# Activations held features by tokens from the out projection on, in a two-layer decoder step on eight cores

## The chip, the cores and the metric

The kernel runs on the 8 cores of one Trainium2 chip, one program per core, with no exchange between the cores. The metric is the device time in microseconds of the slowest core. The profile comes from one further execution, and its rows are those of its slowest core, core 7.

## What is computed

One inference step of a two-layer trunk with model width 1024, for 512 prompt tokens and 8 sampled tokens. The whole weight set is needed once. Cut to what matters here:

```
def half_ffn(x, g, w_gate, w_up, w_down):          # inner width 2816
    h = rms_norm(x, g)
    return x + 0.5 * ((silu(h @ w_gate) * (h @ w_up)) @ w_down)

# layer 0:  x = half_ffn(x);  x = x + concat(o_a, o_b) @ w_out_ab;  x = half_ffn(x)
# layer 1:  x = half_ffn(x);  x = x + c_mixer(rms_norm(x));         x = half_ffn(x)
# y = rms_norm(x)

def c_mixer(h, buf, w_in, w_conv, w_out):
    bg, cg, u = split(h @ w_in, 3)
    ext = concat([buf, cg * u])
    y = w_conv[0]*ext[0:L] + w_conv[1]*ext[1:1+L] + w_conv[2]*ext[2:2+L]
    return (bg * y) @ w_out, ext[L:]
```

o_a is a latent attention (prompt and paged cache), o_b a gated linear recurrence. Everything is fp32.

## The kernel before, in words

Precision comes from splitting each fp32 operand into a rounded part of type fp32r (hi) and a rest (lo). A product is hi x hi + hi x lo + lo x hi, three matmuls in one PSUM accumulation.

The first FFN and the projections of the first mixer handle all 516 token columns on every core. From the first out projection on, each core keeps only its own window of W = 67 tokens: 64 of the prompt, 2 before them that the convolution needs, and one sampled token. This tail is where the change lies. It holds three FFNs (no = 1, 2, 3), the convolution mixer, and the norms between them.

In the tail the activations lie tokens by features. `x_tok` is [67, 1024]. A matmul holds 67 token columns of `x_hi` or `x_lo` (128 features by 67 tokens) as its loaded operand and streams 512 columns of a weight block. Its output is [67 tokens, 512 features] in one PSUM bank (`multiply_tokens`, lines 646 to 648). The next matrix needs features on the partitions again, so the results are turned 128 features at a time with `nc.tensor.transpose`. `norm` turns x_tok (8 turns, line 2072), `inner_turn` the product of gate and up (line 2103), `v_turn` and `bg_turn` the convolution's v and bg. The factor of the RMS norm is one number per token, and thus per partition. It is applied when gate, up, cg, u and bg leave PSUM (`scale=x_fac`), so the projections can start before it is known: `norm` on ScalarE squares x_tok with a sum (line 1059), and takes Ln and Exp (lines 1065 and 1067) while TensorE is at the first gate unit.

Weights come in units of 2048 elements on each of 128 partitions, 1 MB (`T_UNITS`). The out projection has 4, an FFN has 22 for gate and up in 6 blocks (five of 512 columns, one of 256) and 11 for down, the convolution has 12 and its out projection 4. From the out projection on that makes 119 units. SP (`unit_load`, lines 619 and 621) loads them in order into 14 raw slots, each as soon as the unit before in its slot is used. ScalarE rounds a unit into one of the hi slots (`unit_hi`, line 608). VectorE writes the rest over the raw slot (`unit_lo`, line 614). `highs(n)` and `lows(n)` place these splits by hand between the other operations of their engines, `HI_AHEAD = 4` and `LO_AHEAD = 3` units ahead of TensorE. `project_x` works a matrix off unit by unit. The out projections take two units for each half of the mixed features, which the second half's `mix_lo_done` releases. Between the halves of the first one stand the 32 one-column matmuls of the sampled token's values (line 2060). PSUM banks are double for gate (0, 1), up (2, 3) and the turns (4, 5); 6 and 7 hold the output of down and of the out projections.

At the end VectorE makes y from x_tok, the factor and a copy of the final gain on all 67 partitions, `g_final`, loaded by SP 20 units before the end. SP stores y as two transfers of 67 rows by 2048 bytes (line 750).

Of the kernel before, what the change touches and what calls it, by code (L numbers as in the profile page):

```python
# [107 lines left out]
DOWN_T = T_EL // D_MODEL  # L108
# [15 lines left out]

AB_OUT_HALVES, C_OUT_HALVES = (1, 0), (0, 1)
for _i in AB_OUT_HALVES:
    for _c in range(2):
        TU0.setdefault("ab_out", len(T_UNITS))
        T_UNITS.append((f"ab_out{_c}", 4 * _i, 4, COLS))
N_MID = len(T_UNITS)  # L130


def _ffn_stream(no):
    for j, width in enumerate(FF_BLOCKS):
        _stream(f"gate{no}_{j}", KC, width)
        _stream(f"up{no}_{j}", KC, width)
    TU0[f"down{no}"] = len(T_UNITS)
    for k0 in range(0, FC, DOWN_T):
        T_UNITS.append((f"down{no}", k0, DOWN_T, D_MODEL))

# [3 lines left out]
for _j in range(2):  # L144
    for _name in ("cg", "u", "bg"):
        _stream(f"{_name}_{_j}", KC, COLS)
for _i in C_OUT_HALVES:
    for _c in range(2):
        TU0.setdefault("c_out", len(T_UNITS))
        T_UNITS.append((f"c_out{_c}", 4 * _i, 4, COLS))  # L150
_ffn_stream(3)
N_T = len(T_UNITS)

# [47 lines left out]
for _name, _width in (("ident", P), ("ones", P), ("later", P), ("same", P), ("upto", 68), ("after", 68), ("pairs", 68), ("causal", 66),  # L201
                      ("chunk", 8), ("sel", HEADS), ("rope", 5 * ROPE), ("before", 1), ("real", 6), ("row", 1), ("eps", 1), ("g_kv", KV_LORA),
                      ("g_q", QC), ("g_out", 1), ("taps", 3 * KC), ("norm", 6 * KC), ("conv", 2 * KC)):
    C_AT[_name] = _c
    _c += _width
# [5 lines left out]
        ("xw_turned", 2), ("squares_summed", 1), ("cq_turned", 1), ("kv_turned", CC), ("pe_turned", 1), ("q_mm", 2), ("decay_mm", BLOCKS),  # L211
# [22 lines left out]
def build(nc, dram):  # L234
    ctx = ExitStack()
    with ctx:
# [55 lines left out]
        def R(n):  # L292
# [24 lines left out]
        mix_hi, mix_lo = tiles_at(R(40) + U_B * (MID_RAW + 1), end, ("mix_hi", [P, KC, W], F32R), ("mix_lo", [P, KC, W], F32R))  # L317
        x_tok, = tiles_at(at_gate, at_h, ("x_tok", [W, D_MODEL]))
# [40 lines left out]
        x_hi, x_lo, x_gained, at_hi, at_lo, gated, inner, g_final, bg_t = tiles_at(  # L359
            R(0), R(16), ("x_hi", [P, KC, W], F32R), ("x_lo", [P, KC, W], F32R), ("x_gained", [P, KC, W]), ("at_hi", [P, FC, W], F32R), ("at_lo", [P, FC, W], F32R),  # L360
            ("gated", [W, 2, COLS]), ("inner", [W, 2, COLS]), ("g_final", [W, D_MODEL]), ("bg_t", [P, KC, W]))
# [19 lines left out]
        x_ss, x_fac = small[0:W, 90:91], small[0:W, 91:92]  # L381
# [277 lines left out]

        HI_AHEAD, LO_AHEAD = 4, 3
# [5 lines left out]
        C_NORM = 2  # L669

# [10 lines left out]
        def _(sp):  # L681
# [45 lines left out]
            for n in range(MID_RAW, N_T):  # L727
# [98 lines left out]
        def _(act):  # L826
# [228 lines left out]

            def norm(no):

                act.wait_ge(*step("x_step", 2 * no + 2))
# [5 lines left out]
                act.wait_ge(*step("x_squared", no + 1))  # L1064
                act.activation(x_fac, x_ss, ACT.Ln, bias=const("eps", 1, win), scale=1.0 / D_MODEL).then_inc(S("x_log"), 1)
                act.wait_ge(*step("x_log", no + 1))
                act.activation(x_fac, x_fac, ACT.Exp, scale=-0.5).then_inc(S("x_factor"), 1)

            def ffn(no):
                def inner_hi(j):  # L1070
                    n, width = NB * (no - 1) + j, FF_BLOCKS[j]
                    act.wait_ge(*step("inner_turned", n + 1))
                    act.activation(at_hi[:, 4 * j:4 * j + width // P, :].rearrange("p c t -> p (c t)"), bank[4 + j % 2][:, 0:width // P * W], ACT.Copy) \
                        .then_inc(S("inner_hi"), 1)

                for j, width in enumerate(FF_BLOCKS):
                    n = NB * (no - 1) + j
                    gates, ups = block_units(no, j)
                    highs(gates[-1] + HI_AHEAD)
                    act.wait_ge(*step("unit_used", ups[0]))  # L1080
                    if j == 0:
                        act.wait_ge(*step("x_factor", FFN_NORM[no] + 1))
                    if n >= 2:
                        act.wait_ge(*step("inner_made", n - 1))
                    act.activation(gated[:, j % 2, 0:width], bank[j % 2][win, 0:width], ACT.Silu, scale=x_fac).then_inc(S("gated"), 1)
                    highs(ups[-1] - 1 + HI_AHEAD)
                    if j:
                        inner_hi(j - 1)
                    highs(ups[-1] + HI_AHEAD)
                n0 = TU0[f"down{no}"]  # L1090
                highs(n0 + 1 + HI_AHEAD)
                inner_hi(NB - 1)
                highs(n0 + FC // DOWN_T - 1 + HI_AHEAD)

            def conv():
                def gate_kept(j, k):

                    act.wait_ge(*step("unit_used", TU0[f"{('cg', 'bg')[k]}_{j}"] + 2))
                    if j == 0 and k == 0:
                        act.wait_ge(*step("x_factor", C_NORM + 1))  # L1100
                        act.wait_ge(*step("inner_made", 2 * NB))
                    if j:
                        act.wait_ge(*step(("v_made", "bg_turned")[k], j))
                    act.activation(gated[:, k, :], bank[k][win, :], ACT.Copy, scale=x_fac).then_inc(S("c_gates"), 1)

                def bg_turn_kept(j):
                    act.wait_ge(*step("bg_turned", j + 1))
                    act.activation(bg_t[:, 4 * j:4 * j + 4, :].rearrange("p c t -> p (c t)"), bank[5][:, 0:4 * W], ACT.Copy).then_inc(S("bg_t_kept"), 1)

# [4 lines left out]
                for j in range(2):  # L1114
                    cg, u = TU0[f"cg_{j}"], TU0[f"u_{j}"]
                    if j:
                        gate_kept(0, 1)
                    highs(cg + HI_AHEAD)
                    if j:
                        bg_turn_kept(0)  # L1120
                    highs(cg + 1 + HI_AHEAD)
                    gate_kept(j, 0)
                    highs(u + HI_AHEAD)
                    if j:
                        mix_high(0)
                    highs(TU0[f"bg_{j}"] + 1 + HI_AHEAD)
                n = TU0["c_out"]
                gate_kept(1, 1)
                highs(n + HI_AHEAD)
                bg_turn_kept(1)  # L1130
                mix_high(1)
                highs(n + 3 + HI_AHEAD)

            highs(N_MID + 1)
# [4 lines left out]
            conv()  # L1139
            norm(FFN_NORM[3])  # L1140
# [4 lines left out]
        def _(dve):  # L1145
# [136 lines left out]
            for i in range(2):  # L1282
                dve.wait_ge(*step("xw_turned", i + 1))
                dve.tensor_scalar(x_tok[:, 512 * i:512 * (i + 1)], bank[i][win, :], const("real", 1, win, first=4), None, ALU.mult).then_inc(S("xw_kept"), 1)
# [238 lines left out]
            def residual(b, scale, *done):  # L1523

                for i in range(2):
                    dve.wait_ge(*step(*done[i]))
                    xs = x_tok[:, 512 * i:512 * (i + 1)]
                    if scale is None:
                        dve.tensor_tensor(xs, xs, bank[b + i][win, :], ALU.add).then_inc(S("x_step"), 1)
                    else:  # L1530
                        dve.scalar_tensor_tensor(xs, bank[b + i][win, :], scale, xs, op0=ALU.mult, op1=ALU.add).then_inc(S("x_step"), 1)

            def norm(no):
                for i in range(2):
                    dve.wait_ge(*step("x_turned", 2 * no + i + 1))
                    dve.tensor_tensor(x_gained[:, 4 * i:4 * i + 4, :], bank[4 + i][:, 0:4 * W].rearrange("p (c t) -> p c t", t=W),
                                      const("norm", 4, first=KC * NORM_GAIN[no] + 4 * i).unsqueeze(2).to_broadcast([P, 4, W]), ALU.mult) \
                        .then_inc(S("x_gained"), 1)
                for i in range(2):
# [803 lines left out]
```

## Time and profile before

| | us |
|---|---|
| median of 3 runs | 993.84 |
| lowest and highest run | 990.01, 1003.93 |
| the profiled execution's own time | 992.19 |
| its span, first to last instruction, core 7 | 990.7 |
| spans of the other cores | 970.4 to 988.2 |
| share of the span: TensorE, VectorE, ScalarE busy | 92%, 69%, 52% |
| mean granted TensorE clock, core 7 | 0.947 |

The span is that of one execution, and its time is 1.5 us longer than the span. PE is TensorE's matmul side and PEld its load of the held operand, which can run beside a matmul. A matmul's record is longer than the distance to the next one's start, since matmuls are pipelined. So a busy share of PE does not say that it runs at its peak. PEclk is the granted clock as a share of 2.4 GHz: 0.50 is 1.2 GHz.

### The profile page before, as it was taken

To read this page: it belongs to the slowest core of one execution; us is meant where nothing else is said; L and a number is where in the kernel's file an instruction comes from. 1 tells how busy PE (TensorE), PEld (TensorE's weight loads), DVE (VectorE), ACT (ScalarE), POOL (GpSimd) and SP (SyncE) were. 2 spreads that over 40 slices of the span, in tenths; PEclk is the share of its full clock that TensorE was granted. 3 is DMA by queue.
4 is the path that set the end of the run, shared out by engine and by line. 5 is a ranking of instruction groups with operands and counts; after the bars stand their busy time and mean duration, and the time that the engine had idled before them with its cause. 6 is when DMAs were issued, how large, how long until landed. Compare 5 with 4: busy or idle time off the path is not lost.

```text
span 990.7 us, 15953 instructions; the slowest of 8 cores (970.4 to 990.7 us)
## 1 busy us (share of the span) xinstructions
PE 908.1 (92%) x5741; PEld 726.2 (73%) x5741; DVE 683.1 (69%) x799; ACT 516.1 (52%) x610; POOL 45.0 (5%) x51
## 2 busy tenths in 40 slices
PE   5999999999999998999967997899999999989992
PEld 4999999999999998777655585466556655556651
DVE  4879985468997664365612614798879888978791
ACT  5745552225554334353601324777677777766761
POOL 0000000000000001201333000000000000000000
PEclk9999999999999999999966966999999999989996
DMA  7513233523332823722344089899999999999940
GB/s 220 145 48 104 92 85 96 142 62 107 108 97 74 239 68 118 212 88 76 97 156 153 2 282 331 301 327 338 342 319 345 340 332 321 336 345 324 336 166 11
DMA packets 34972, 190.28 MB, mean 192 GB/s; under 512 B 4526, under 2 KB 4568, under 8 KB 18319
## 3 DMA queue, kind: packets, MB, share of 16 engines
q1 hardware_dynamic: 31632, 175.15, 54.4%
q0 software_dynamic: 3264, 14.12, 4.5%
q8 instruction: 47, 0.77, 0.4%
q14 instruction: 29, 0.24, 0.1%
HBM read 187.91 MB, written 0.89 MB: 191 GB/s over the span
## 4 chain that ended last, share of the span: by engine, by line
PE 76%; DVE 7%; issue 5%; DMA 4%; ACT 3%; SPq 2%; another core or an unknown queue 1%; DVEq 0%; ACTq 0%
PE banks L646 11%; PE banks L648 11%; PE banks L647 11%; PE banks L1689 6%; PE banks L1691 6%; PE banks L1690 6%; PE banks L481 5%; PE banks L483 5%; PE banks L482 5%; DMA sb_t_raw<-in_w_t 3%; DVE sb_t_lo L614 2%; SPq L621 2%; DMA sb_x<-in_x 1%; PE banks L1970 1%
## 5 line engine op out<-in xcount | busy, mean ns | idle before, releaser
L614 DVE TENSOR_TENSOR sb_t_lo<-sb_t_raw,sb_t_hi 128x2048 fp32r<-128x2048 f32 (+2 forms) x131 | 293.2, 2262 | 48.2 <-ACT sb_t_hi L608 47.9
L608 ACT ACTIVATE sb_t_hi<-sb_t_raw 128x2048 fp32r<-128x2048 f32 (+2 forms) x131 | 247.2, 1897 | 99.4 <-PE banks L648 80.5
L646 PE MATMUL banks<-sb_t_hi,sb_x_hi 128*67 128x512 f32 (+1 forms) x336 | 129.6, 386 | 9.2 <-DVE sb_x_lo L1541 8.2
L647 PE MATMUL banks<-sb_t_lo,sb_x_hi 128*67 128x512 f32 (+1 forms) x336 | 128.9, 384 | 0.0
L648 PE MATMUL banks<-sb_t_hi,sb_x_lo 128*67 128x512 f32 (+1 forms) x336 | 128.7, 383 | 0.0
L483 PE MATMUL banks<-sb_a_hi,sb_w_lo 128*128 128x258 f32 x352 | 99.8, 283 | 0.0
L481 PE MATMUL banks<-sb_a_hi,sb_w_hi 128*128 128x258 f32 x352 | 99.5, 283 | 0.2 <-DVE sb_a_lo L1198 0.2
L482 PE MATMUL banks<-sb_a_lo,sb_w_hi 128*128 128x258 f32 x352 | 99.4, 282 | 0.0
L1689 PE MATMUL banks<-sb_sum_hi,sb_w_hi 128*128 128x258 f32 x288 | 82.2, 285 | 3.8 <-DVE sb_gate L1214 2.2
L1690 PE MATMUL banks<-sb_sum_lo,sb_w_hi 128*128 128x258 f32 x288 | 81.5, 283 | 0.0
L1691 PE MATMUL banks<-sb_sum_hi,sb_w_lo 128*128 128x258 f32 x288 | 81.4, 283 | 0.0
L646 PEld LDWEIGHTS banks<-sb_t_hi,sb_x_hi 128*67 128x67 f32 x336 | 47.2, 140 | 36.8 <-issue 12.3
L397 ACT ACTIVATE sb_w_hi<-sb_raw 128x768 fp32r<-128x768 f32 (+2 forms) x40 | 33.7, 843 | 73.6 <-PE banks L483 70.0
L648 PEld LDWEIGHTS banks<-sb_t_hi,sb_x_lo 128*67 128x67 f32 x336 | 47.0, 140 | 28.0 <-issue 1.8
L481 PEld LDWEIGHTS banks<-sb_a_hi,sb_w_hi 128*128 128x128 f32 x352 | 66.6, 189 | 0.4 <-issue 0.4
L483 PEld LDWEIGHTS banks<-sb_a_hi,sb_w_lo 128*128 128x128 f32 x352 | 66.5, 189 | 0.0
L482 PEld LDWEIGHTS banks<-sb_a_lo,sb_w_hi 128*128 128x128 f32 x352 | 66.4, 189 | 0.0
L403 DVE TENSOR_TENSOR sb_w_lo<-sb_raw,sb_w_hi 128x768 fp32r<-128x768 f32 (+2 forms) x40 | 38.2, 956 | 40.7 <-ACT sb_w_hi L397 38.4
L647 PEld LDWEIGHTS banks<-sb_t_lo,sb_x_hi 128*67 128x67 f32 x336 | 47.0, 140 | 26.2 <-issue 1.8
L646 PE MATMUL banks<-sb_t_hi,sb_h_hi 128*128 128x512 f32 (+4 forms) x144 | 53.7, 373 | 8.7 <-DVE sb_t_lo L614 7.6
L1689 PE MATMUL banks<-sb_b_hi,sb_w_hi 128*128 128x258 f32 x216 | 61.4, 284 | 0.0
L1690 PE MATMUL banks<-sb_b_lo,sb_w_hi 128*128 128x258 f32 x216 | 61.0, 282 | 0.0
(387 smaller groups left out, 1915.9 us busy)
## 6 DMA issues: line engine op xcount, KB each, us to landing
sb_t_raw<-in_w_t SPq DMA_DIRECT2D x127, 1024.0 KB, 17.1
sb_w_raw<-in_w_group SPq DMA_DIRECT2D x36, 512.0 KB, 4.1
sb_raw<-in_w SPq DMA_DIRECT2D x16, 384.0 KB, 4.1
sb_raw<-in_w SPq DMA_DIRECT2D x16, 320.0 KB, 4.9
sb_raw<-in_w SPq DMA_DIRECT2D x8, 512.0 KB, 5.6
sb_x<-in_x SPq DMA_DIRECT2D x4, 516.0 KB, 10.2
sb_t_raw<-in_w_t SPq DMA_DIRECT2D x2, 768.0 KB, 8.1
sb_t_raw<-in_w_t SPq DMA_DIRECT2D x2, 576.0 KB, 7.4
```

The lines of the kernel that those rows point to most:

```text
L403: nc.vector.tensor_tensor(w_lo[slot][:, 0:w, :], raw[slot][:, 0:w, :], w_hi[slot][:, 0:w, :], ALU.subtract).then_inc(S("w_lo_done"), 1)
L481: nc.tensor.matmul(out, wh, xh, start=first and t == 0, stop=False)
L482: nc.tensor.matmul(out, wh, xl, start=False, stop=False)
L483: mm = nc.tensor.matmul(out, wl, xh, start=False, stop=last and t == len(chunks) - 1)
L608: nc.scalar.activation(t_hi[HI_SLOT[n]][:, 0:chunks * width], t_raw[RAW_SLOT[n]][:, 0:chunks * width], ACT.Copy).then_inc(S("unit_hi"), 1)
L614: nc.vector.tensor_tensor(t_lo[RAW_SLOT[n]][:, 0:chunks * width], t_raw[RAW_SLOT[n]][:, 0:chunks * width], t_hi[HI_SLOT[n]][:, 0:chunks * ...
L646: nc.tensor.matmul(out, token_hi(k), wh, start=first and i == 0, stop=False)
L647: nc.tensor.matmul(out, token_hi(k), wl, start=False, stop=False)
L648: mm = nc.tensor.matmul(out, token_lo(k), wh, start=False, stop=last and i == len(parts) - 1)
L1689: mm(to, wh, xh, start=start and i == 0, stop=False, skip_group_check=not start)
L1690: mm(to, wh, xl, start=False, stop=False, skip_group_check=not start)
L1691: last = mm(to, wl, xh, start=False, stop=i == KC // 2 - 1, skip_group_check=not start)
```

## The change

From the out projection on, activations lie features by tokens throughout. A matmul holds a 128 x 128 weight block and streams 134 columns: the 67 of hi and the 67 of lo side by side (`x_parts`, `at_parts`, `mix`, each [128, chunks, 134]). Two matmuls a block take the place of three: weight hi by [hi | lo] and weight lo by [hi | lo]. The output is [128 features, 134]; the two halves are added when it leaves PSUM. So the product lo x lo is now computed too. No result has to be turned. A unit of weights is 16 blocks of 128 x 128, listed as pairs (k, m). down runs through all 22 k for two output chunks m at a time, so the first pairs of x are ready while the others run.

The norm's factor is now one number per column. It is taken from a sum over partitions, by matmuls with a matrix of ones, squared chunk by chunk (`sum_squares`). It lies on all partitions (`r_own`) and is multiplied into x before x is split, so ahead of the projections. `x_own` [128, 8, 67] takes x_tok's place, `HI_AHEAD` becomes 3, gate has banks 0 and 1, up 2 and 3 (one buffer each), down 4 to 7. The final gain is a column of the constants, y is stored as [128, 8, 67] in two transfers from 128 partitions, and the host turns it.

```diff
+def _features(name, matrix, blocks):
+    TU0[name] = len(T_UNITS)
+    for at in range(0, len(blocks), T_EL // P):
+        T_UNITS.append((matrix, blocks[at:at + T_EL // P], T_EL // P, P))
...
+    _features(f"down{no}", f"down{no}", [(k, m) for pair in range(KC // 2) for k in range(FC) for m in (2 * pair, 2 * pair + 1)])
...
-        HI_AHEAD, LO_AHEAD = 4, 3
+        HI_AHEAD, LO_AHEAD = 3, 3
...
-                if n == N_T - 20:
-                    sp.dma_start(g_final[:], dram["g_final"]).then_inc(S("g_final_loaded"), 16)
             for i in range(2):
                 sp.wait_ge(*step("y_ready", i + 1))
-                sp.dma_start(dram["y"][:, COLS * i:COLS * (i + 1)], inner[:, i, :]).then_inc(S("y_stored"), 16)
+                sp.dma_start(dram["y"][:, 4 * i:4 * i + 4, :], x_gained[:, 4 * i:4 * i + 4, :]).then_inc(S("y_stored"), 16)
...
@@ scalar
             def norm(no):
-                act.activation(gated[:].rearrange("p a c -> p (a c)"), x_tok[:], ACT.Square, accum_out=x_ss).then_inc(S("x_squared"), 1)
+                square_own(no, len(PIECES[no]) - 1)
+                act.wait_ge(*step("x_summed", no + 1))
+                act.activation(r_own[:], bank[SUM_BANK[no]][:, 0:W], ACT.Ln, bias=const("eps", 1), scale=1.0 / D_MODEL).then_inc(S("x_log"), 1)
+                act.wait_ge(*step("x_log", no + 1))
+                act.activation(r_own[:], r_own[:], ACT.Exp, scale=-0.5).then_inc(S("x_factor"), 1)
                 if no < 4:
                     for i in range(2):
-                        act.wait_ge(*step("x_gained", 2 * no + i + 1))
+                        act.wait_ge(*step("x_normed", 2 * no + i + 1))
                         act.activation(x_hi[:, 4 * i:4 * i + 4, :], x_gained[:, 4 * i:4 * i + 4, :], ACT.Copy).then_inc(S("x_hi_done"), 1)
...
             def ffn(no):
+                    act.wait_ge(*step("unit_used", gates[-1] + 1))
+                    act.activation(grouped(gate_lo, 0, count), halves(0, count)[1], ACT.Copy).then_inc(S("g_lo_kept"), 1)
...
+                    act.activation(gated[:, 0:count, :], gate_sum[:, 0:count, :], ACT.Silu).then_inc(S("gated"), 1)
...
@@ vector
+                    dve.tensor_tensor(grouped(gate_sum, 0, count), halves(0, count)[0], grouped(gate_lo, 0, count), ALU.add).then_inc(S("g_summed"), 1)
...
+                    dve.tensor_tensor(grouped(up_sum, 0, count), halves(2, count)[0], grouped(up_lo, 0, count), ALU.add).then_inc(S("u_summed"), 1)
+                    dve.tensor_tensor(inner[:, 0:count, :], up_sum[:, 0:count, :], gated[:, 0:count, :], ALU.mult).then_inc(S("inner_made"), 1)
...
@@ tensor
-            for c in range(KC):
-                done = turned(bank[c // 4][win, c % 4 * P:(c % 4 + 1) * P], x[:, c, window], ident)
...
+            def features(n, moving, out, first, last, ready=None):
+                wait("unit_lo", n + 1)
+                for i, (k, m) in enumerate(T_UNITS[n][1]):
+                    at = slice(i * P, (i + 1) * P)
+                    if ready:
+                        ready(k)
+                    mm(out(m), t_hi[HI_SLOT[n]][:, at], moving[:, k, :], start=first(k, m), stop=False, skip_group_check=True)
+                    done = mm(out(m), t_lo[RAW_SLOT[n]][:, at], moving[:, k, :], start=False, stop=last(k, m), skip_group_check=True)
...
+            def sum_squares(no, i):
+                first, count = PIECES[no][i][0:2]
+                wait("x_squared", PIECE0[no] + i + 1)
+                for m in range(first, first + count):
+                    done = mm(bank[SUM_BANK[no]][:, 0:W], ones, x_square[:, m, :], start=m == 0, stop=m == KC - 1, skip_group_check=True)
...
             def ffn(no):
-                def inner_turn(j):
...
-                        done = turned(bank[4 + j % 2][:, c * W:(c + 1) * W], inner[:, j % 2, c * P:(c + 1) * P], ident[win, win])
...
+                for j in range(NB):
+                    if n:
+                        wait("g_summed", n)
+                    project_x(f"gate{no}_{j}", 0, FFN_NORM[no] if j == 0 else None)
+                    if n:
+                        wait("u_summed", n)
+                    project_x(f"up{no}_{j}", 2, None)
```

## Rows read from the trace of the kernel before

**Rows 1.** Stretches: PE, PEld, DVE, ACT, POOL busy, granted clock, DMA share, GB/s
```profile
575.60:601.00 25.40, 21.26 (x116) 20.27 (x115) 6.80 (x11) 8.94 (x15) 0.00 (x0) 0.50 1.00 325
601.00:606.20 5.20, 5.12 (x12) 2.83 (x13) 0.17 (x1) 0.00 (x0) 0.00 (x0) 0.50 1.04 326
606.30:609.00 2.70, 2.70 (x13) 1.65 (x12) 0.44 (x1) 1.92 (x1) 0.00 (x0) 0.99 1.00 334
609.10:612.70 3.60, 3.60 (x33) 3.51 (x31) 3.10 (x2) 1.91 (x1) 0.00 (x0) 1.00 0.99 348
613.20:619.70 6.50, 5.54 (x13) 3.06 (x14) 0.74 (x4) 1.90 (x1) 0.00 (x0) 0.50 1.02 344
...
650.00:950.00 300.00, 289.25 (x1373) 179.94 (x1372) 256.65 (x175) 218.13 (x163) 2.17 (x5) 0.98 1.00 336
```

**Rows 2.** Groups by line and form, 570 to 1000 us: busy us, mean ns, idle
```profile
L614 DVE TENSOR_TENSOR sb_t_lo<-sb_t_raw,sb_t_hi 128x2048 fp32r<-128x2048 f32 x119 | 268.9, 2284 | 32.0 <-ACT sb_t_hi L608 31.7
L608 ACT ACTIVATE sb_t_hi<-sb_t_raw 128x2048 fp32r<-128x2048 f32 x119 | 226.8, 1915 | 67.6 <-PE banks L648 53.1 <-DMA sb_t_raw<-in_w_t 14.2 <-issue 0.3
L646 PE MATMUL banks<-sb_t_hi,sb_x_hi 128*67 128x512 f32 x288 | 116.1, 403 | 9.2 <-DVE sb_x_lo L1541 8.2 <-DVE sb_t_lo L614 1.1
...
L646 PEld LDWEIGHTS banks<-sb_t_hi,sb_x_hi 128*67 128x67 f32 x336 | 47.2, 140 | 36.8 <-issue 12.3
...
L646 PE MATMUL banks<-sb_t_hi,sb_x_hi 128*67 128x256 f32 x48 | 13.5, 282 | 0.0
...
L1541 DVE TENSOR_TENSOR sb_x_lo<-sb_x_gained,sb_x_hi 128x268 fp32r<-128x268 f32 x8 | 3.1, 434 | 1.9 <-ACT sb_x_hi L1063 1.9
```

**Rows 3.** TensorE in order of time, 668 to 669 us: start, length, instruction
```profile
668.05 0.39 PE L646 MATMUL banks<-sb_t_hi,sb_x_hi 128*67 128x512 f32 x1
668.28 0.39 PE L647 MATMUL banks<-sb_t_lo,sb_x_hi 128*67 128x512 f32 x1
...
668.74 0.41 PE L2103 MATMUL banks<-sb_cst,sb_inner 67*128 67x67 f32 x4
```

**Rows 4.** Loads of 128 columns, matmuls beside them, and line 1829
```profile
L1689 PEld LDWEIGHTS banks<-sb_sum_hi,sb_w_hi 128*128 128x128 f32 x64 | 12.1, 189 | 1.0 <-issue 1.0
...
L2103 PEld LDWEIGHTS banks<-sb_cst,sb_inner x66: 138/141/144, 645.8 to 946.7; 67*128 67x128 f32 x66
...
100.30 0.28 PE L1691 MATMUL banks<-sb_sum_hi,sb_w_lo 128*128 128x258 f32 x1
100.42 0.28 PE L1689 MATMUL banks<-sb_sum_hi,sb_w_hi 128*128 128x258 f32 x1
...
467.85 4.03 PE L1829 MATMUL banks<-sb_w_uq,sb_cq_gained 128*67 128x384 f32 x12
```

**Rows 5.** Order of time: load-bound matmuls at the low and at the full clock
```profile
577.78 2.66 PE L1956 MATMUL banks<-sb_qe_t,sb_state 128*128 128x14 f32 x12
...
609.07 3.63 PE L2060 MATMUL banks<-sb_lat_t,sb_w_ukv 128*128 128x1 f32 x32
...
614.16 0.67 PE L646 MATMUL banks<-sb_t_hi,sb_mix_hi 128*67 128x512 f32 x1 [1.46 <-DVE sb_mix_lo L1519]
```

**Rows 6.** Order of time: the norm between two FFNs, and the last one's Ln
```profile
722.12 0.39 PE L648 MATMUL banks<-sb_t_hi,sb_at_lo 128*67 128x512 f32 x1
...
725.20 1.28 ACT L1065 ACT_TABLE_LOAD   x1
725.55 0.45 PE L646 MATMUL banks<-sb_t_hi,sb_x_hi 128*67 128x512 f32 x1 [1.66 <-DVE sb_x_lo L1541]
...
975.32 0.30 ACT L1065 ACTIVATE sb_small<-sb_small,sb_cst 67x1 f32<-67x1 f32 x1
```

**Rows 7.** The store's stretch, and two other stores: KB, us to landing
```profile
977.60:990.60 13.00, 0.00 (x0) 0.00 (x0) 0.00 (x0) 0.00 (x0) 0.00 (x0) 0.50 0.06 21
...
out_state_p<-sb_state POOLq DMA_DIRECT2D x1, 256.0 KB, 5.5
...
out_ckv<-sb_kv_tok POOLq DMA_DIRECT2D x1, 65.0 KB, 2.0
```

More of the change, by code:

```diff
@@ L145 @@
     for _name in ("cg", "u", "bg"):
[L146 to L150, printed above, removed]
+        _features(f"{_name}_{_j}", _name, _columns(_j, COLS))
+_features("c_out", "c_out", _out_blocks(C_OUT_HALVES))
 _ffn_stream(3)
 N_T = len(T_UNITS)
+DOWN_N = FC * KC // (T_EL // P)
 MID_RAW, ALL_RAW = 5, 14
@@ L1110, in mix_high @@
+                for p in range(3):
+                    highs(TU0[f"down{no}"] + PAIR_END[p] + HI_AHEAD + 1)
+                    square_own(FFN_NORM[no] + 1, p)
+                highs(TU0[f"down{no}"] + DOWN_N + HI_AHEAD)
+            def conv():
                 def mix_high(j):
@@ L1533, in norm @@
[L1533 to L1539, printed above, removed]
-                    dve.wait_ge(*step("x_hi_done", 2 * no + i + 1))
-                    dve.tensor_tensor(x_lo[:, 4 * i:4 * i + 4, :], x_gained[:, 4 * i:4 * i + 4, :], x_hi[:, 4 * i:4 * i + 4, :], ALU.subtract) \
-                        .then_inc(S("x_lo_done"), 1)
@@ new lines, in norm @@
+            def norm(no):
+                dve.wait_ge(*step("x_factor", no + 1))
+                dve.wait_ge(*step("x_gained", PIECE0[no] + len(PIECES[no])))
+                for i in range(2):
+                    xs = x_gained[:, 4 * i:4 * i + 4, :]
+                    dve.tensor_tensor(xs, xs, r_own[:].unsqueeze(1).to_broadcast([P, 4, W]), ALU.mult).then_inc(S("x_normed" if no < 4 else "y_ready"), 1)
+                if no < 4:
+                    for i in range(2):
+                        dve.wait_ge(*step("x_hi_done", 2 * no + i + 1))
+                        dve.tensor_tensor(x_lo[:, 4 * i:4 * i + 4, :], x_gained[:, 4 * i:4 * i + 4, :], x_hi[:, 4 * i:4 * i + 4, :], ALU.subtract) \
+                            .then_inc(S("x_lo_done"), 1)
@@ L1647, in _ @@
                 ffn(no)
[L1648 removed]
             norm(C_NORM)
             conv()
[L1651 removed]
+            residual(FFN_NORM[3], 0)
+            residual(FFN_NORM[3], 1)
             norm(FFN_NORM[3])
             ffn(3)
[L1654 to L1660 removed]
+            norm(4)
         @block.tensor
@@ L2043, in _ @@
                 sample_steps(t)
-            mix_n = [TU0["ab_out"]]
-            def mix_unit(last_half):
-                n = mix_n[0]
-                mix_n[0] += 1
-                unit(n, [(bank[6 + int(T_UNITS[n][0][-1])][win, :], slice(0, W))], mix_hi, mix_lo, not last_half, last_half)
-            wait("mix_lo_done", 1)
-            mix_unit(False)
-            mix_unit(False)
-            wait("lat_t_kept", 1)
-            for h in range(HEADS):
-                at = HEADS * NOPE + h // 2 * P
-                for c in range(CC):
-                    done = mm(bank[0][:, h:h + 1], w_ukv[:, c, at:at + P], lat_t[:, c, h:h + 1], start=c == 0, stop=c == CC - 1)
@@ new lines, in out_at, with out_units @@
+            def out_at(base, m0=0):
+                return lambda m: bank[base + (m - m0) // 2][:, (m - m0) % 2 * 2 * W:((m - m0) % 2 + 1) * 2 * W]
+            def out_units(name, halves_of, bank_of, ready_count, between):
+                n = TU0[name]
+                for i, h in enumerate(halves_of):
+                    wait("mix_lo_done", ready_count[i])
+                    for q in range(2):
+                        features(n, mix, out_at(bank_of[q], 4 * q), lambda k, m: i == 0 and k == 4 * h and m % 2 == 0,
+                                 lambda k, m: i == 1 and k == 4 * h + 3)
+                        n += 1
+                    if i == 0 and between:
+                        between()
@@ new lines, in sample_values @@
+            def sample_values():
+                wait("lat_t_kept", 1)
+                for h in range(HEADS):
+                    at = HEADS * NOPE + h // 2 * P
+                    for c in range(CC):
+                        done = mm(bank[0][:, h:h + 1], w_ukv[:, c, at:at + P], lat_t[:, c, h:h + 1], start=c == 0, stop=c == CC - 1)
+                done.then_inc(S("sample_mm"), 1)
+            out_units("ab_out", AB_OUT_HALVES, AB_OUT_BANKS, (1, 4), sample_values)
+            def sum_squares(no, i):
+                first, count = PIECES[no][i][0:2]
+                wait("x_squared", PIECE0[no] + i + 1)
+                for m in range(first, first + count):
+                    done = mm(bank[SUM_BANK[no]][:, 0:W], ones, x_square[:, m, :], start=m == 0, stop=m == KC - 1, skip_group_check=True)
+                if i == len(PIECES[no]) - 1:
+                    done.then_inc(S("x_summed"), 1)
@@ L2166, in _ @@
+            def conv():
+                for j in range(2):
+                    for k, name in enumerate(("cg", "u", "bg")):
+                        if j:
+                            wait("c_summed", k + 1)
+                        project_x(f"{name}_{j}", 2 * k, C_NORM if j == 0 and k == 0 else None)
+                out_units("c_out", C_OUT_HALVES, C_OUT_BANKS, (5, 6), None)
+            sum_squares(0, 0)
+            sum_squares(0, 1)
+            ffn(1)
+            ffn(2)
             conv()
-            norm(FFN_NORM[3])
+            sum_squares(FFN_NORM[3], 0)
@@ L2270, in constants @@
     put("conv", by_chunk(i["state_conv"][0][core]))
+    put("g_final", by_chunk(i["final_norm_g"]))
+    put("keep", np.broadcast_to(real[W0:W0 + HALO], (P, HALO)))
     return cst
@@ L2328 @@
     out = {k: [got[core][f"out_{k}"] for core in range(CORES)] for k in OUTS}
+    out["y"] = [a.transpose(2, 1, 0).reshape(W, D_MODEL) for a in out["y"]]
     def prompt(name, first):
```

407 lines of the change are left out of this document (160 added, 247 removed).

## The prediction

> **What bounds the kernel now.** I read the views in this order: the engines' line, the stretches with granted clock and DMA, the groups by line and form, then the order of time where the spacing of single matmuls counts.
>
> TensorE is busy 92% of the span (the table above), but that misleads from 601 us on. The 512-column matmuls are recorded with a mean of 403 ns, and the 256-column ones with 282 [rows 2]. Those durations overlap: the next one starts 0.23 us after the last [rows 3]. A unit of weights (2048 elements on each partition) is 12 of them, 2.75 us. From 650 to 950 us the DMA share is 1.00 at 336 GB/s [rows 1], so a unit of 1.049 MB needs 3.1 us. The last stage runs at the pace of the weights' DMA. TensorE waits a little for it and has a tail of its own behind it. The stage goes from 601.08 us to about 971.9. It works through 119 units: 4 of the out projection, 33 for each of three FFNs, 12 and 4 for the convolution.
>
> **What the change does to TensorE.** A unit was 4 blocks by 3 products by 512 columns, with a load of 67 columns ahead of each. It becomes 16 blocks by 2 products: 32 matmuls of 134 columns, each with a load of 128 columns. That is 4288 streamed columns for 6144, but 4096 loaded columns for 804. So the load has to be priced.
>
> - Stream: from 512 to 256 columns the mean falls by 121 ns [rows 2], 0.47 ns a column. 134 columns take some 62 ns at the full clock.
> - Load: a 67-column load has a record of 140 ns, a 128-column one 189 ns in this same type [rows 2, 4], 0.80 ns for each column between them. What a 128-column load costs when nothing longer covers it shows in line 2060: 32 matmuls of one column in 3.63 us, or 112 ns each [rows 5]. At the low clock line 1956 shows it: 12 matmuls of at most 14 columns in 2.66 us. With the last one's record of 0.33 us taken off, 11 steps of 212 ns remain; I take 213, as 128 columns at two cycles of 1.2 GHz each [rows 5].
> - A load overlaps the stream before it: 258-column matmuls with such loads start every 0.12 us [rows 4].
>
> So the load sets the pace of the new pair: 112 ns at 2.4 GHz, 213 ns at 1.2. A unit takes 32 x 112 = 3.58 us or 32 x 213.3 = 6.83 us. Both are above the DMA's 3.1, and TensorE becomes the bound either way. As to bounds, if loads did not overlap, a pair would be 112 + 62 = 174 ns. If a load cost what it costs in the turns (4 in 0.41 us, the last record 0.22 of it: 62 ns a pair, [rows 3]), the unit would be 2.0 us.
>
> The Trainium skill ("TensorE: Matmul & The Clock Gate", section "LDWEIGHTS (loading the stationary operand)") gives a load as its columns over 1.2, in ns. That is 107 ns here and speaks against the change. The 112 ns agree with it; the 212 ns at the low clock are twice as much.
>
> **Which clock.** This decides the size. The granted clock is 0.50 from 575.6 to 601 us although TensorE is busy 21.26 of 25.4 us, much of it with matmuls bound by their loads. It rises to 0.99 only behind 5 us of 512-column matmuls end to end. It is high through line 2060's load-bound stretch and 0.50 right behind it [rows 1]. So loads do not hold the clock up; streamed columns do. The new stage begins in the low state, and its pairs stream for 112 ns of each 213. Before, each norm boundary cost one dip, and the dense stream behind it brought the clock back. Now nothing dense follows. The two bounds are full clock throughout and 1.2 GHz throughout. The start of the stage, at 0.50 and without a dense stream, is nearest to the second, and I take that. What speaks against it is that no row shows a stream that is half dense for long.
>
> **The sum, on the profiled execution** (span 990.7; its time 992.19, 1.5 around it; the median of the three runs is 1.65 above that).
>
> - Start of the out projection: 601.1, as before. The 8 turns and the vector copies before the mixer go, two vector copies come; under 1 us, left at nothing.
> - 119 units x 32 x 213.3 ns = 812.3.
> - Line 2060's 32 loads, now at the low clock, 6.8; the wait for the sample's mix_lo behind it 1.5 as before [rows 5].
> - Four norm boundaries. Before, 722.35 to 725.55: 3.2 us [rows 6], since the factor was applied later, under cover. Now the chain is in front of the first gate unit. It has two residual steps and the square (at most the 0.43 of a 128x268 operation, [rows 2]), and the sums over partitions: 2 or 4 fp32 blocks, two records each, at 213 ns: 0.85 or 1.7. Then come the table load of 1.28, Ln 0.30 [rows 6], Exp no longer, and scaling, x_hi and x_lo at 0.43 each, and about nine hand-overs of 0.1 to 0.3. That is 7 us behind an FFN and 8.4 behind an out projection, 31 for the four; half or 1.3 times that is possible.
> - End: from the last matmul to the ready output 6.0 by the same terms.
> - Store: before, two transfers of 67 rows took 13 us with the DMA share at 0.06, one engine of sixteen [rows 7]. Now there are 128 rows of 1 KB. The nearest rows are 2.0 us for 65 KB and 5.5 us for 256 KB on 128 partitions; I take 3.3. That gives back some 9.5.
>
> 601.1 + 812.3 + 8.3 + 31 + 6 + 3.3 = 1462.0; with 1.5 around it 1463.5, on the median's footing **1465 us**.
>
> What is counted at nothing. The DMA (3.1 us a unit) is under TensorE's 6.8, and the 268 KB of g_final leave SP's queue. The splits are 1.92 us on ScalarE and 2.28 on VectorE a unit [rows 2]. A gate/up block adds three copies and four vector operations of about 0.43 to them, 11 us on VectorE in 27. At the high clock that would be 11 in 14, still covered. The single PSUM buffer of gate and up adds waits for g_summed and u_summed, but two units of the other projection lie between. Were that cover gone, it would cost about 1 us a block. Queued behind it on TensorE is the whole stream, and SP, which waits for slots. The bg chain before the second half of c_out has the first half's two units as cover; without them it would be 4 us once. 82 turns at 62 ns in the FFNs and the convolution go, and 32 of the norms; 7 us of TensorE, inside a count that is now made of pairs alone.
>
> **Rivals.**
>
> 1. *The clock is granted.* For: half a stream is far more than line 1956 has. Against: the start in the low state. 119 x 3.58 = 426, some 3 for the first low microseconds, 3.6 + 1.5 for the sample, norms 26, end and store 9: 601 + 469 + 3.2 around = **1073**.
> 2. *Loads are not hidden* at all, 174 ns a pair: 119 x 5.57 = 663, so **1310**. Against: the 0.12 us steps with a 128-column load in each. The Trainium skill (same page, "What overlaps and what doesn't") says that a load overlaps a running matmul only when its row group differs, which would be this rival; those 0.12 us contradict it.
> 3. *A short stream falls back to the rate of plain fp32.* Line 1829 streams 384 columns in two records, 12 in 4.03 us [rows 4]. Less the last record's overhang of 0.16 that is 0.32 each, 1.68 ns a column for both records, or 225 ns for 134. The stream is dense then and the clock high: 119 x 7.2 = 857, **1501**. For: no fp32r matmul under 256 columns is in the rows. Against: nothing at 256 to 288 hints at it.
> 4. *The other side: the load is cheap.* If a 128-column fp32r load took what it takes in the turns, a pair would be 62 ns and a unit 2.0 us. The stage would stay at the DMA's pace. The end saves 9.5 us, and the 268 KB of g_final, as many as y's and as one-sided, up to 13 of the weights' time: 994 - 22.5, about **971**. The mechanism decides for faster as soon as a pair costs less than 3.1 us / 32 = 96 ns. The Trainium skill ("Weight-path perf modes — Fast Weight Load (FWL) and DoubleRow", same page) has such a load, about twice as quick, for 128 weights that are not FP32. For: the turns' 128-column loads have a record of 141 ns [rows 4]. Against: the fp32r record of 189 ns, and the 112 ns of line 2060.
>
> **Chances.** Low clock throughout 0.70; clock granted for most of the stage 0.17; not hidden 0.02; short stream 0.04; cheap load 0.05 (0.04 of it below -2%, 0.01 within); anything between with a mixed clock 0.02. The likeliest one's own range is 1440 to 1495 (pairs of 213 to 219 ns, norm chains 15 to 40). To hold 8 in 10 the range has to reach the granted clock: 1055 to 1505. About 2% is what a measurement of this kernel can tell from no change. Faster 0.04, within 0.01, slower 0.95.
>
> **What would show it.** PE records of 134 columns 213 ns apart with PEclk at 0.5 in all slices from 600 us on, 3808 of them; a DMA share near 0.45 there; ScalarE and VectorE waiting for TensorE; gaps of 7 to 8 us at the four norms with a table load inside; under 4 us from the store's issue to the end. 112 ns at PEclk 1.0 is rival 1, 225 at a high clock rival 3, 62 rival 4. A fall of the clock in stretches only, or a pair under 96 ns, makes the prediction wrong.

## The result, and the profile after

| | before | after |
|---|---|---|
| median, us (5 runs each) | 992.68 | 1459.35 |
| lowest and highest | 990.01, 1003.93 | 1457.23, 1486.82 |
| the profiled execution's slowest core, span | 990.7 | 1455.7 |
| mean granted clock of that core | 0.947 | 0.685 |

The ratio is 1.467, with a 95% interval of 1.455 to 1.479. The forecast was 1465 us, 5.6 us above the median. In the run of 1486.82 us two cores had a lower granted clock than the rest, a state that some executions show whatever the kernel, and the ratio leaves such runs out.

From the page of the kernel after: the engines' line, then the granted clock and what the DMA moved, in 40 slices of 36 us.

```profile
PE 1388.9 (95%) x8007; PEld 1341.3 (92%) x8007; DVE 704.2 (48%) x877; ACT 517.6 (36%) x652; POOL 43.5 (3%) x51
...
PEclk9999999999999878555555555555555555555555
...
DMA  5332323326352434933443433344433443434100
```

Every slice from the seventeenth on has a granted clock of 0.5. In the slices ahead of it, the stages that the change doesn't touch, it was high. Stretches of the last stage, with the columns of [rows 1]:

```profile
601.00:1000.00 399.00, 389.98 (x1825) 389.27 (x1825) 154.62 (x126) 127.26 (x118) 0.00 (x0) 0.50 0.42 155
1000.00:1440.00 440.00, 432.16 (x2023) 431.50 (x2023) 168.94 (x154) 131.25 (x117) 2.18 (x5) 0.50 0.32 120
```

Where [rows 1] had 336 GB/s with every DMA engine busy, 155 and 120 GB/s are left. TensorE is busy 98% of these stretches, and in [rows 2] the split on ScalarE still waited partly for the DMA. Now it waits for TensorE. The groups after (busy us, mean ns, idle before) answer to [rows 2]:

```profile
L2058 PE MATMUL banks<-sb_x_parts,sb_t_hi 128*128 128x134 f32 x1248 | 519.9, 417 | 12.9 <-DVE sb_x_parts L1570 12.9
...
L2058 PEld LDWEIGHTS banks<-sb_x_parts,sb_t_hi 128*128 128x128 f32 x1248 | 415.4, 333 | 13.5 <-issue 13.5
...
L623 ACT ACTIVATE sb_t_hi<-sb_t_raw 128x2048 fp32r<-128x2048 f32 x117 | 222.1, 1904 | 133.7 <-PE banks L2059 133.7
```

The records of 417 ns overlap, as they did before. The pace is read from the starts, in the order of time after:

```profile
799.63 0.42 PE L2058 MATMUL banks<-sb_at_parts,sb_t_hi 128*128 128x134 f32 x1
799.74 0.33 PEld L2059 LDWEIGHTS banks<-sb_at_parts,sb_t_lo 128*128 128x128 f32 x1
799.85 0.42 PE L2059 MATMUL banks<-sb_at_parts,sb_t_lo 128*128 128x134 f32 x1
799.95 0.33 PEld L2058 LDWEIGHTS banks<-sb_at_parts,sb_t_hi 128*128 128x128 f32 x1
800.06 0.42 PE L2058 MATMUL banks<-sb_at_parts,sb_t_hi 128*128 128x134 f32 x1
```

A matmul with its load starts every 0.21 us (median 213 ns over the 3808 of a core, the 5th and 95th of a hundred at 210 and 217). The loads start at the same distance, each beside the matmul ahead of it.

The wait at the second FFN's norm, from the chain of waits after (start, us, what), answers to [rows 6]:

```profile
863.20 0.23 PE banks L2059
...
863.52 0.31 DVE sb_x_own L1553
...
863.92 0.31 DVE sb_x_own L1555
...
864.31 0.32 ACT sb_x_square L1087
...
864.77 1.11 PE banks L2092 x4
...
865.95 1.28 ACT L1093
867.24 0.33 ACT sb_r_own L1093
...
867.65 0.27 ACT sb_r_own L1095
...
868.08 0.45 DVE sb_x_gained L1566
...
868.61 0.44 ACT sb_x_parts L1099
...
869.14 0.45 DVE sb_x_parts L1570
...
869.73 0.45 PE banks L2058
```

From 863.20 us, where the next pair would have started, to 869.73, where it did, are 6.53 us. It is a chain through three engines, and the table load of 1.28 us (line 1093) is its longest link. The end has the same chain and the store behind it. Order of time and the store's DMA issue (KB, us to landing), after:

```profile
1447.52 0.41 PE L2059 MATMUL banks<-sb_at_parts,sb_t_lo 128*128 128x134 f32 x1
...
1453.11 0.82 SPq L778 DMA_DIRECT2D out_y<-sb_x_gained  x2
```

```profile
out_y<-sb_x_gained SPq DMA_DIRECT2D x2, 134.0 KB, 1.8
```

2.6 us from the issue to the end of the span, where [rows 7] had 13.0 us of nothing but this store.

### The profile page after: what moved, and what is told of

It reads as the page before. It is cut to its first block, busy times and chain, and to the rows that moved or that the text cites. A ratio compares the mean times of both kernels' runs of the same rounds, so it can differ in the third digit from the quotient of the medians.

```text
span 1455.7 us, 20727 instructions; the slowest of 8 cores (1437.5 to 1455.7 us)
## 1 busy us (share of the span) xinstructions
PE 1388.9 (95%) x8007; PEld 1341.3 (92%) x8007; DVE 704.2 (48%) x877; ACT 517.6 (36%) x652; POOL 43.5 (3%) x51
## 4 chain that ended last, share of the span: by engine, by line
PE 90%; issue 3%; DVE 3%; ACT 2%; another core or an unknown queue 1%; DMA 1%; SPq 0%; DVEq 0%; ACTq 0%
PE banks L2058 28%; PE banks L2059 28%; PE banks L1701 4%; PE banks L1703 4%; PE banks L1702 4%; PE banks L496 4%; PE banks L498 4%; PE banks L497 4%; PE banks L661 2%; PE banks L662 2%; PE banks L663 2%; PE banks L2092 1%; DMA sb_x<-in_x 1%; PE banks L1976 1%
## 5 line engine op out<-in xcount | busy, mean ns | idle before, releaser
L2058 PE MATMUL banks<-sb_x_parts,sb_t_hi 128*128 128x134 f32 x1248 | 519.9, 417 | 12.9 <-DVE sb_x_parts L1570 12.9
L2059 PE MATMUL banks<-sb_x_parts,sb_t_lo 128*128 128x134 f32 x1248 | 519.8, 417 | 0.0
L2058 PEld LDWEIGHTS banks<-sb_x_parts,sb_t_hi 128*128 128x128 f32 x1248 | 415.4, 333 | 13.5 <-issue 13.5
L2059 PEld LDWEIGHTS banks<-sb_x_parts,sb_t_lo 128*128 128x128 f32 x1248 | 415.6, 333 | 0.0
L2058 PE MATMUL banks<-sb_at_parts,sb_t_hi 128*128 128x134 f32 x528 | 220.3, 417 | 0.0
L2059 PE MATMUL banks<-sb_at_parts,sb_t_lo 128*128 128x134 f32 x528 | 219.9, 416 | 0.0
L2058 PEld LDWEIGHTS banks<-sb_at_parts,sb_t_hi 128*128 128x128 f32 x528 | 175.8, 333 | 0.0
L2059 PEld LDWEIGHTS banks<-sb_at_parts,sb_t_lo 128*128 128x128 f32 x528 | 175.8, 333 | 0.0
L1579 DVE TENSOR_TENSOR sb_gate_sum<-banks,sb_gate_lo 128x268 f32<-128x268 f32 (+1 forms) x18 | 7.4, 414 | 119.0 <-ACT sb_gate_lo L1109 119.0
L1582 DVE TENSOR_TENSOR sb_up_sum<-banks,sb_up_lo 128x268 f32<-128x268 f32 (+1 forms) x18 | 7.5, 414 | 114.6 <-ACT sb_up_lo L1119 114.6
```

The lines of the kernel that those rows point to most:

```text
L2058: mm(out(m), t_hi[HI_SLOT[n]][:, at], moving[:, k, :], start=first(k, m), stop=False, skip_group_check=True)
L2059: done = mm(out(m), t_lo[RAW_SLOT[n]][:, at], moving[:, k, :], start=False, stop=last(k, m), skip_group_check=True)
```

## The experiments

The theory: a pair (one load and its matmul) costs what its 128-column load costs, 112 ns at 2.4 GHz and 213 at 1.2, and a stream of such pairs doesn't bring the clock back once it is low. The rivals were those of the prediction. Times of before are those of the same comparison. The first four kernels were compared with a before of 990.75 us (3 runs), the last three with one of 990.53 us (11 runs).

### Streaming 256 columns in place of 134

```diff
-                    mm(out(m), t_hi[HI_SLOT[n]][:, at], moving[:, k, :], ...)
+                    both = moving[:, k, 0:P].unsqueeze(1).to_broadcast([P, 2, P])
+                    mm(out(m), t_hi[HI_SLOT[n]][:, at], both, ...)
```

The same for the weights' low part, and PSUM regions of 256 columns. The last six of the 134 columns get the products of others, so the kernel leaves part of the output out.

> The changed kernel with one edit: every matmul of the tail streams 256 columns instead of 134 (the first 128 of the moving operand, read twice), with the same 128-column load. The last six columns of lo are replaced by others, so that part of the correction is left out. Theory (the 1.2 GHz clock is kept low by a stream that fills only half of a load-bound pair): a denser stream brings the clock back though it is 1.9 times the columns; pairs 117 to 122 ns at PEclk 1.0, 3808 x 0.119 = 453 us of pairs instead of 812, the time 1090 to 1115. Rival 'the clock is low for another reason (back-to-back loads of 128 columns, or current)': PEclk stays 0.5, a pair stays 213 ns (256 columns at 1.2 GHz are 213 too), the time 1455 to 1465. Rival 'the load costs 213 ns at any clock': PEclk 1.0, but the time as now.

Measured: **1108.18 us** (2 runs), ratio 1.119 (1.114 to 1.123). It does 1.9 times the columns of after in 351 us less. Granted clock in slices, and a stretch of its last stage:

```profile
PEclk9999999999999999996776899998999989999999
```

```profile
650.00:950.00 300.00, 289.55 (x2365) 288.95 (x2363) 199.15 (x174) 159.02 (x143) 2.18 (x5) 0.98 0.78 255
```

The clock comes back behind every norm, and a pair starts every 120 ns (median). 2365 matmuls stand in 300 us where after has 1825 in 399. The loads are the same ones, so they don't keep the clock low by themselves. Of the 467 us that the change costs, 351 or more are the clock's.

### A dense stretch once, ahead of the first FFN

```diff
             sum_squares(0, 1)
+            fill(N_MID, 3, 24)
             ffn(1)
```

`fill` is 24 matmuls of 512 columns into a bank that nobody reads, while the norm's factor is made.

> The changed kernel with 24 matmuls of 512 columns, of no use, put on TensorE once, in the wait for the norm ahead of the first FFN of the tail. Theory (two states that each keep themselves: the pair stream does not raise the clock, but keeps it once it is high, and a gap of several us loses it): the filler raises the clock, the whole FFN runs at PEclk 1.0 with pairs of 112 ns (33 units, 33 x 3.25 = 107 us less), and the clock falls at the next norm and stays low to the end: 1459 - 107 + 4 = about 1355. Rival 'a half-dense stream loses the high clock by itself': it falls within some us behind the filler, 1455 to 1465. Rival 'once high it stays high over the norm gaps': 1459 - 370 = about 1085.

Measured: **1352.04 us** (1 run), 107 less than after for work worth nothing. The page's clock and three stretches, the first in the first FFN:

```profile
PEclk9999999999999987955999755555555555555555
```

```profile
630.00:740.00 110.00, 110.00 (x935) 108.38 (x934) 76.18 (x63) 64.07 (x60) 0.00 (x0) 0.97 0.86 264
760.00:1000.00 240.00, 230.88 (x1081) 230.47 (x1082) 91.34 (x80) 77.91 (x73) 0.00 (x0) 0.51 0.42 149
1000.00:1330.00 330.00, 327.38 (x1535) 327.05 (x1534) 131.20 (x116) 97.95 (x88) 2.17 (x5) 0.50 0.32 112
```

The first FFN ran at 0.97 with 935 instructions in 110 us. The clock fell in the next norm's wait, at 763 us on this core and in that same wait on the seven others. From there the same kind of stream ran at half the pace to the end and never got it back. In this execution the stream kept the clock that it started with, the high one and the low one.

### Something dense in every wait of TensorE

```diff
+            fill(N_MID, 3, 20)
             ffn(1)
+            wait("u_summed", NB)
+            fill(TU0["gate2_0"], 3, 20)
             ffn(2)
...
```

Likewise ahead of the convolution and the third FFN, 16 ahead of the out projection, and 16 in and behind the sample's values. That makes 112 in all (the text below counts 104).

> The changed kernel with matmuls of 512 columns, of no use, in every wait of TensorE in the tail: 16 ahead of the out projection, 2 after every second head of the sample's values and 8 behind them, 20 in each of the four norm chains (104 in all). Theory: the clock rises once and stays at 2.4 GHz to the end; pairs 112 ns, units 3.58 us; the price is TensorE's own rate: rival 1's sum of the prediction, 1073, give or take 20, still 8% slower than before since the load of 128 columns costs 112 ns. If loads were cheap at the full clock the time would be near 990. If the fillers do not hold the clock: 1460 to 1475.

Measured: **1082.83 us** (2 runs, 1082.4 and 1083.25). Every product of after is computed. Clock, a stretch, and the order of time:

```profile
PEclk9999999999999999997695899999999989999999
```

```profile
601.00:1000.00 399.00, 393.99 (x3337) 387.49 (x3337) 272.00 (x240) 221.15 (x203) 2.17 (x5) 0.97 0.77 269
```

```profile
720.00 0.28 PE L2064 MATMUL banks<-sb_at_parts,sb_t_lo 128*128 128x134 f32 x1
...
720.12 0.27 PE L2063 MATMUL banks<-sb_at_parts,sb_t_hi 128*128 128x134 f32 x1
...
720.23 0.28 PE L2064 MATMUL banks<-sb_at_parts,sb_t_lo 128*128 128x134 f32 x1
```

A pair of 134 columns with a 128-column load takes 112 ns at the full clock (mean 111.7, the gaps left out). That is rival 1's kernel, 10 us above its 1073. It also settles rivals 2 and 3: with loads not hidden these steps would be 174 ns, at the slow rate of plain fp32 225. The Trainium skill ("TensorE: Matmul & The Clock Gate", section "LDWEIGHTS (loading the stationary operand)") gives a load as its columns over 1.2, in ns, which is 107 ns here. The trace comes within 5 ns of that at 2.4 GHz. At 1.2 GHz the 213 ns measured are twice the figure, and there the measurement decides.

### The load of 67 columns in place of 128

```diff
+                    wide = P if k == (4 if T_UNITS[n][0] == "ab_out" else 0) else W
-                    at = slice(i * P, (i + 1) * P)
+                    at = slice(i * P, i * P + wide)
```

Of each block only 67 of the 128 output features are computed, except for the first k, which makes the whole region. All matmuls and all transfers remain.

> The changed kernel with the loaded operand cut from 128 to 67 columns of each weight block, except in the first k of each accumulation; the same number of matmuls, the same 134 streamed columns. Output features 67 to 127 of each chunk are left with the first k alone. Theory (the load of 128 columns sets the pair): load and stream are then alike (67 columns at two cycles, 134 at one), the stream is dense, the clock comes back, a pair takes some 62 ns, the weights' DMA is the bound again at 3.1 us a unit, VectorE close behind it: the time 965 to 1010. Rival 'a short stream has a floor or runs at plain fp32's rate, whatever is loaded': pairs stay over 112 ns, the time over 1050. Rival 'the clock falls for the sake of short matmuls': PEclk 0.5, pairs of 112 ns, about 1075.

Measured: **981.78 us** (1 run), 33% less than after. Order of time, and a stretch:

```profile
799.91 0.23 PE L2060 MATMUL banks<-sb_at_parts,sb_t_hi 128*67 128x134 f32 x1
...
799.98 0.23 PE L2061 MATMUL banks<-sb_at_parts,sb_t_lo 128*67 128x134 f32 x1
...
800.04 0.23 PE L2060 MATMUL banks<-sb_at_parts,sb_t_hi 128*67 128x134 f32 x1
```

```profile
650.00:950.00 300.00, 249.18 (x3183) 240.28 (x3181) 263.89 (x236) 216.41 (x198) 2.17 (x5) 0.93 1.00 335
```

The pair falls to 65 ns, close to the 62 that 134 streamed columns were put at. The weights' DMA is the bound again at 335 GB/s, and the clock comes back (0.93 in this stretch). That it does so because the columns now stream for most of the pair is an inference, which the padded stream above supports. One number, the loaded columns, moved both the pace and the clock. It is also what rival 4 says of a quick pair: under 96 ns for each the kernel is 9 us below the before of its comparison.

### The stream of 68 columns in place of 134

```diff
+                    wide = 2 * W if k == (4 if T_UNITS[n][0] == "ab_out" else 0) else W + 1
-                    mm(out(m), t_hi[HI_SLOT[n]][:, at], moving[:, k, :], ...)
+                    mm(out(m)[:, 0:wide], t_hi[HI_SLOT[n]][:, at], moving[:, k, 0:wide], ...)
```

All but one column of the products with the activations' low part is left out, except for the first k.

> The changed kernel with 68 columns streamed in place of 134 (hi and one column of lo), except for the first k of each accumulation; the products of the weights with lo are left out with them. The same 128-column loads, the same number of matmuls. Theory (the load alone sets the pair): the clock stays at 1.2 GHz, a pair stays 213 ns, the time 1453 to 1463, though half of the streamed columns are gone. Rival 'the streamed columns count': 1459 x (a part in proportion), under 1250.

Measured: **1465.34 us** (1 run), 6 above the median of after and 2 above the top of what was expected. The 6 us lie ahead of the tail: on the slowest core it starts at 601.8 us, where after's slowest started at 593.4, and from the first pair to the last it takes 853.9 us against 854.1. Order of time:

```profile
799.83 0.41 PE L2059 MATMUL banks<-sb_at_parts,sb_t_hi 128*128 128x68 f32 x1
799.97 0.33 PEld L2060 LDWEIGHTS banks<-sb_at_parts,sb_t_lo 128*128 128x128 f32 x1
800.04 0.41 PE L2060 MATMUL banks<-sb_at_parts,sb_t_lo 128*128 128x68 f32 x1
```

Half the columns, and still 0.21 us. Together with the experiment before, this shows that the load sets the pair of after, and that its stream adds nothing.

### The kernel before with its one-sided transfers split

```diff
-                sp.dma_start(dram["y"][:, COLS * i:COLS * (i + 1)], inner[:, i, :]).then_inc(S("y_stored"), 16)
+                for rows in (slice(0, 64), slice(64, W)):
+                    sp.dma_start(dram["y"][rows, COLS * i:COLS * (i + 1)], inner[rows, i, :]).then_inc(S("y_stored"), 16)
```

The same for g_final. This takes from the change its only gain, the end. "One-sided" means that one DMA engine of the sixteen carries the transfer.

> The kernel before with one part of the change in another form: y's two stores and the load of g_final go as rows 0 to 63 and rows 64 to 66 instead of 67 rows at once. Theory (a transfer of 67 rows is carried by one DMA engine of sixteen, one of 64 rows by all): from the last store's issue to the end 2 to 4 us in place of 13, 9 to 11 us less, and up to 13 more if g_final's 268 KB on one engine held the weights up: the time 968 to 984, ratio 0.975 to 0.991. Rival 'the 13 us are the write's own latency': no change, 988 to 995.

Measured: **978.27 us** (7 runs), ratio 0.988 (0.986 to 0.990). That is 1.2% below before, under the 2% that the prediction asked of a difference but outside the interval. Order of time at the end of before (core 7, span 990.7), then of this kernel (core 0, span 986.2):

```profile
976.91 0.94 SPq L750 DMA_DIRECT2D out_y<-sb_inner  x2
```

```profile
981.56 1.41 DVE L1661 SCALAR_TENSOR_TENSOR sb_inner<-sb_x_tok,sb_small,sb_g_final 67x512 f32<-67x512 f32 x2 [3.38 <-ACT sb_small L1069]
982.38 2.14 SPq L752 DMA_DIRECT2D out_y<-sb_inner  x4
```

From the first store's issue to the end of the span are 3.8 us, where before it were 13.8. These 10 us are most of the 12.3 between the medians. The rest is g_final's, or noise. In the profiled executions the tail takes 370.7 us from its first matmul to its last before and 367.9 here (median of the eight cores), so g_final's share is some 3 us. The Trainium skill ("DMA: Bandwidth & Descriptors", section "Why a DMA increments its semaphore by 16 and not by 1") has the rule: a transfer uses the largest number of engines, up to 16, that divides the slowest dimension of both its sides. By that rule 67 rows have one engine, 64 rows 16 and 3 rows 3. The trace agrees for the 67 rows: the DMA share of 0.06 in [rows 7] is one engine of 16.

### The same, with dense matmuls in its norm waits

```diff
+                for _ in range(6):
+                    mm(bank[1][:], t_hi[HI_SLOT[n]][:, 0:P], t_hi[HI_SLOT[n]][:, 0:COLS], start=True, stop=True)
```

> The kernel of e5_rows64 with 6 matmuls of 512 columns, of no use, in TensorE's wait for each of the four norms. Theory (the dips of the clock at the norms cost the kernel before nothing, since its tail goes at the pace of the weights' DMA): the same as e5_rows64 within 0.5%, fewer dips of PEclk. Rival 'the dips cost TensorE's time': 4 dips of some 6 us at half the clock, up to 12 us less than e5_rows64.

Measured: **976.64 us** (8 runs), ratio 0.987 (0.985 to 0.990), the same as without them within the noise. The granted clock without them, then with them:

```profile
PEclk9999999999999999999967865799999999989999
```

```profile
PEclk9999999999999999999987886799999999999998
```

There are fewer dips. In the profiled executions the tail takes 364.0 us from first to last matmul with them and 367.9 without (median of the cores), so some 4 us may be in it. The medians of the runs differ by 1.6, less than their intervals can tell. What brought after 377 us brings next to nothing here. The dense stream of before gets its clock back by itself, and the weights' DMA covers the dips but for those few us.

## Why the prediction was right, and where it was not

The bound, by its steps:

- *The load sets the pace of the pair, and no term of the stream remains.* Right: 213 ns after, 112 at the full clock, 65 with 67 loaded columns, 213 with 68 streamed ones. (The stream's 62 ns are 63 by the prediction's own 0.47 ns a column. Nothing hangs on it.)
- *TensorE becomes the bound either way.* Right: 6.83 us a unit against the DMA's 3.1, and 3.6 in the kernel with full clock, where the DMA share is 0.77.
- *The clock stays low from the start of the stage.* Right in what it gave: one piece at 0.50, 888.8 us long on the slowest core (from 568.9 us, ahead of the tail), and 0.50 from 595 to 1430 us on all eight. Its reason was half of the truth. "Loads do not hold the clock up; streamed columns do" is too simple, since in the kernel with one dense stretch the same pairs kept the full clock for an FFN, loads, half stream and all. What after lacks is not a stream that holds the clock but one that raises it. In the kernel with one dense stretch the clock was lost in a norm's wait. Whether filled waits help by leaving no idle time or by being dense was not separated.

The sum, on the slowest core of the profiled execution:

| term | predicted | measured |
|---|---|---|
| start of the out projection | 601.1 | 593.4 |
| 119 units of 32 pairs | 812.3 | 812.3 |
| sample's values and the wait behind | 8.3 | 8.1 |
| four norm boundaries | 31 | 26.0 |
| sums of squares between the units of down | none | 7.3 |
| last matmul to the end | 9.3 | 8.2 |
| span | 1462.0 | 1455.7 |

The measured terms add up to 1455.3. A boundary is the distance between the two pairs around it (6.68 to 6.73 us) less the 0.21 of a pair. The sample's part is in the order of time after:

```profile
607.07 6.92 PE L2083 MATMUL banks<-sb_lat_t,sb_w_ukv 128*128 128x1 f32 x32
...
615.17 0.45 PE L2058 MATMUL banks<-sb_mix,sb_t_hi 128*128 128x134 f32 x1 [1.18 <-DVE sb_mix L1537]
```

- **A term that was missed.** The prediction priced the sums of squares that stand in the wait of a norm, and not those between the units of down. There they wait for nothing, but each is four records on an engine that is now the bound:

```profile
855.32 0.41 PE L2059 MATMUL banks<-sb_at_parts,sb_t_lo 128*128 128x134 f32 x1
855.53 1.05 PE L2092 MATMUL banks<-sb_x_square,sb_cst 128*128 128x67 f32 x4
856.34 0.46 PE L2058 MATMUL banks<-sb_at_parts,sb_t_hi 128*128 128x134 f32 x1
```

  From 855.53 to 856.34 are 0.81 us, three times in each of three FFNs: 7.3 us. The step that failed is the sentence that 7 us of turns go "inside a count that is now made of pairs alone". As much came in as had gone out.
- **Terms that were mis-sized.** The boundaries took 6.5 us for the 7 and 8.4 in the text. The operations on 134 elements took 0.31, not 0.43. Behind the out projection and the convolution all 16 records of the sums stand in the wait, 3.7 us where the prediction had 4 blocks and 1.7 us, but the residual steps, the square and the table load lie beside them. The chain of waits after has there:

```profile
629.06 1.71 PE banks L2092 x8
...
630.81 1.96 PE banks L2092 x8
...
632.85 0.33 ACT sb_r_own L1093
```

  So these two cost 6.5 us as well. The end took 5.6 to the store and 2.6 for it, for 6.0 and 3.3.
- **The start.** 7.7 us earlier on this core than the row of before on core 7. The change has no part in it that the traces show: over the eight cores the out projection starts from 580.5 to 601.1 us before and from 575.1 to 593.4 after, with medians of 589.1 and 590.9. From there to the last pair are 854.1 or 854.2 us on each core of after.

These misses partly cancel: -7.7, -5.0, -1.1 and -0.2 against +7.3. That the sum came within 6 us of the span is in part luck, as single terms were off by up to 8.

The rivals: rival 1 exists as a kernel (1082.8), and it only takes dense work in the waits. After does not get there by itself. Of its 10 us above 1073 the missed sums of squares are 3.7 at the full clock (9 times 0.41). The four norm boundaries with their useless matmuls take 34.4 us for the 26 of the sum, and the sample's part, with 16 more of them, 11.2 for 5.1. An earlier start, a shorter end and the absence of a low clock in the first pairs give some 7 back. The gain at the end, "some 9.5", was 10 with the kernel before. The up to 13 us for g_final were about 3. That the weights' transfers fill the other engines meanwhile would explain it, and was not tried.

## What to carry to other kernels

Price a matmul by the longer of its load and its stream: holding weights and streaming 134 columns made the load the bound, where holding 67 activations and streaming 512 had hidden it. Then ask at which clock the new stream starts, and whether a stretch without gaps in the streaming is left to raise it. Here the kernel that has the full clock, by useless matmuls in its waits, is some 90 us above before (991 to 1083). By an estimate 57 of them are the load's (119 units at 3.58 us in place of 3.1), and the longer waits at the norms are the largest part of the rest. The low clock took it on to 1459. The one gain of the change, the quick store, was to be had alone, by splitting 67 rows into 64 and 3.

## What was not expected of the hardware

- The two clocks are both steady under one and the same stream: 0.97 for the first FFN and 0.50 for the rest in one execution, with only a norm's wait between.
- The stream of 134 columns behind 67 loaded ones (pairs of 65 ns once the clock was high) brought the clock back, and the one of 256 columns behind 128 (120 ns) too. The one of 134 columns behind 128 stayed low, at 213 ns a pair, for 888 us.
- Four cores showed a granted clock of 0.81, between the two levels, in the kernel with 67 loaded columns: two of them for most of 809 to 954 us, the two others from 26 to 318 us, ahead of anything that the change touches. Two cores of after showed it too, for most of 387 to 546 us, and none in its tail. What it stands for was not tried.
